# A decoder of four mixers in one kernel: gate columns by one product per row block, one weight chunk converted in row halves, the last addition and store in two pieces

### What does this kernel compute?

```python
def rms_norm_2(x, g):
    xf = x.astype(jnp.float32)
    y = xf * lax.rsqrt(jnp.mean(xf * xf, axis=-1, keepdims=True) + EPS)
    return (y * g.astype(jnp.float32)).astype(x.dtype)
...
def gdn_mixer(h, w_in, conv_w, a_log, dt_bias, o_norm, w_out):
    B, L, _ = h.shape
    W, H = GDN_WIDTH, GDN_HEADS
    proj = h @ w_in
    qkv, z, a, b = jnp.split(proj, [3 * W, 4 * W, 4 * W + H], axis=-1)
...
    beta = jax.nn.sigmoid(b.astype(jnp.float32))
    g = -jnp.exp(a_log.astype(jnp.float32)) * jax.nn.softplus(a.astype(jnp.float32) + dt_bias.astype(jnp.float32))
    o = chunk_gated_delta_rule(q, k, v, g, beta)
    o = rms_norm_2(o, o_norm) * jax.nn.silu(z.reshape(B, L, H, GDN_DV))
    return o.reshape(B, L, W) @ w_out

def shared_kv(h, kv_norm, kv_w, kv_forget_bias, kv_k_norm):
    B, L, _ = h.shape
    u = rms_norm_2(h, kv_norm)
    k, v, f = jnp.split(u @ kv_w, [FOX_WIDTH, 2 * FOX_WIDTH], axis=-1)
...
    log_f = jax.nn.log_sigmoid(f.astype(jnp.float32) + kv_forget_bias.astype(jnp.float32))
    c = jnp.cumsum(log_f, axis=1)
    return k, v, c
...
def fox_mixer(h, k, v, c, w_in, q_norm, w_out):
...
    o = fox_attention(q, k, v, c)
    o = o * jax.nn.silu(z.reshape(B, L, FOX_HEADS, HEAD_DIM))
    return o.reshape(B, L, FOX_WIDTH) @ w_out
...
    h = x
    for layer in range(DEPTH):
        if layer < N_A_LAYERS:
            y = gdn_mixer(rms_norm_2(h, gdn_pre_norm[i]), ...)
            h = h + rms_norm_2(y, gdn_post_norm[i])
        else:
            if layer == N_A_LAYERS:
                k_sh, v_sh, c_sh = shared_kv(h, kv_norm, kv_w, kv_forget_bias, kv_k_norm)
            y = fox_mixer(rms_norm_2(h, fox_pre_norm[i]), k_sh, v_sh, c_sh, ...)
            h = h + rms_norm_2(y, fox_post_norm[i])
```

### What does the change do?

- The gate chunks keep their high and low parts side by side in one buffer (`packed`): per row block, the weights of one product are [high | low], 32 or 16 columns wide, and the moving data are both parts of the activations, 512 columns. One product per row block replaces three of 256 columns. The result lies in twice as many rows and columns, and holds low by low too.
- VectorE copies one half of the columns to SBUF and adds the other; the turn of the rows (`few_T`) is a product with a 0/1 matrix that also adds the two row halves, instead of a transpose.
- Chunk 116 is converted in two row halves on ScalarE and VectorE (`hi_rows`, `lo_rows`), and TensorE waits for the first half before its first quarter, for the second before its second.
- The last addition and its store are made in two pieces of 256 columns.
- The lists of the three engines around chunks 115 to 127 are reordered.

```diff
@@ -283,6 +283,7 @@
         LO = [(s_lod, c + 1) for c in range(NC)]
 
         FIRST = {2: 1, 3: 1, 4: 0}
+        SPLIT = 116
 
         def wv(buf, c):
             n = CHUNKS[c]["a"] * CHUNKS[c]["b"]
@@ -290,6 +291,10 @@
 
         def wk(buf, c):
             return wv(buf, c).rearrange("p (k n) -> p k n", k=CHUNKS[c]["a"])
+
+        def packed(c):
+            d = CHUNKS[c]
+            return whi[c % RING][:, 0:2 * d["a"] * d["b"]].rearrange("p (k n) -> p k n", k=d["a"])
 
 
 
@@ -525,6 +530,11 @@
                 if c < 2 and q == 0:
                     if c == 1:
                         L.wait_ge(s_l0, 4)
+                elif c == SPLIT:
+                    if q == 0:
+                        L.wait_ge(s_l0, 8)
+                    elif q == 1:
+                        L.wait_ge(*LO[c])
                 elif 2 <= c < 5 and q % 2 == 0:
                     L.wait_ge(*((s_l0, c + 3) if q == 0 else LO[c]))
                 elif q == (1 if kind == "uq" else 0):
@@ -674,18 +684,16 @@
                     if q % 2 == 0:
                         tok = None
                 elif kind == "few":
-                    n = d["b"]
+                    n = 2 * d["b"]
                     if q == 0:
                         ring(("few", d["i"]), s_fwd, d["i"] + 1)
-                    o = P[bank["few", d["i"]]][0:n, 0:256]
+                    o = P[bank["few", d["i"]]][0:n, :]
                     for k in (2 * q, 2 * q + 1):
                         if stage == "fox":
                             x_ready_kv(k // 2, 1)
                         else:
                             x_ready(stage, k // 2)
-                        mm(o, wh[:, k, :], xh[:, k, :], k == 0)
-                        mm(o, wh[:, k, :], xl[:, k, :], False)
-                        tok = mm(o, wl[:, k, :], xh[:, k, :], False)
+                        tok = mm(o, packed(c)[:, k, :], xpair[:, k, :], k == 0)
                     if q % 2 == 0:
                         tok = None
                 if kind == "in" and q % 2 == 0:
@@ -797,10 +805,12 @@
 
             def few_T(i):
                 n, buf = ((16, rT), (8, cT_))[i]
+                L.wait_ge(s_idr, 1)
                 L.wait_ge(s_fwd, i + 1)
                 b = ring(("fwt", i), s_fx if i else s_few, 1)
                 for t in range(2):
-                    ins = eng.transpose(P[b][:, n * t:n * t + n], buf[0:n, 128 * t:128 * t + 128], ident[0:n, 0:n])
+                    both = pick[0:2 * n, 16 * i:16 * i + n].bitcast(F32)
+                    ins = mm(P[b][:, n * t:n * t + n], buf[0:2 * n, 128 * t:128 * t + 128], both, True)
                 ins.then_inc(s_fwt, 1)
 
             def bias_mm(q_):
@@ -1354,7 +1364,7 @@
             to(116, 1)
             turn_xf(1, 0)
             turn_xf(1, 1)
-            to(115, 2)
+            to(115, 3)
             turn_xf(1, 2)
             turn_xf(1, 3)
             to(120, 1)
@@ -1364,14 +1374,14 @@
             c_mm()
             to(122, 0)
             c_T()
-            to(122, 3)
+            to(122, 1)
             c_bc(0)
             c_bc(1)
             c_bc(2)
             c_bc(3)
-            to(123, 3)
+            to(124, 0)
             qk_T("fox", "k0", 0)
-            to(124, 0)
+            to(124, 1)
             qk_T("fox", "k0", 1)
             to(126, 1)
             qk_T("fox", "q0", 0)
@@ -1443,6 +1453,11 @@
                 L.wait_ge(*((s_row, 16) if ch is None else (s_r0[ch], 16)))
                 act(whi[c][:, a:a + n], raw[c][:, a:a + n], ACT.Copy).then_inc(s_h0, 1)
 
+            def hi_few(c):
+                L.wait_ge(s_raw[c % RING], 16 * (c // RING + 1))
+                L.wait_ge(s_w, full(c - RING))
+                act(packed(c)[:, :, 0:CHUNKS[c]["b"]], wk(raw, c), ACT.Copy).then_inc(s_hi, 1)
+
             def hi_columns(c, ch):
                 L.wait_ge(s_raw[c % RING], 16 * (c // RING + 1))
                 if c >= RING:
@@ -1450,6 +1465,11 @@
                 n = CHUNKS[c]["b"] // 2
                 a = n * ch
                 act(wk(whi, c)[:, :, a:a + n], wk(raw, c)[:, :, a:a + n], ACT.Copy).then_inc(s_h0 if ch == FIRST[c] else s_hi, 1)
+
+            def hi_rows(c, k):
+                L.wait_ge(s_raw[c % RING], 16 * (c // RING + 1))
+                L.wait_ge(s_w, full(c - RING))
+                act(wk(whi, c)[:, 2 * k:2 * k + 2, :], wk(raw, c)[:, 2 * k:2 * k + 2, :], ACT.Copy).then_inc(s_h0 if k == 0 else s_hi, 1)
 
             def hi_second(c):
                 L.wait_ge(s_raw[c], 16)
@@ -2144,7 +2164,7 @@
             xhi("gdn", 0)
             xhi("gdn", 1)
             hi(95)
-            hi(96)
+            hi_few(96)
             squares("gdn")
             xhi("gdn", 2)
             xhi("gdn", 3)
@@ -2295,41 +2315,42 @@
             post_square("gdn", 2)
             xhi_kv(0, 0)
             xhi_kv(0, 1)
-            hi(116)
+            hi_rows(116, 0)
+            hi_rows(116, 1)
             post_square("gdn", 3)
             xhi_kv(0, 2)
             xhi_kv(0, 3)
             rsq("gdn_y1")
+            hi(117)
             xhi_kv(1, 0)
             xhi_kv(1, 1)
             xhi_kv(1, 2)
             xhi_kv(1, 3)
-            hi(117)
             hi(118)
-            squares_f(0)
+            hi_few(119)
             xhi("fox", 0)
-            squares_f(1)
             xhi("fox", 1)
             xhi("fox", 2)
+            squares_f(0)
+            squares_f(1)
+            rsq("fox_x")
             xhi("fox", 3)
-            hi(119)
-            rsq("fox_x")
             hi(120)
             token_major("fox", 0)
+            hi(121)
             token_major("fox", 1)
-            hi(121)
-            hi(122)
             head_squares("fox", "k0")
             forget_exp()
             forget_ln()
             rsq("fox_k0")
+            hi(122)
             hi(123)
             hi(124)
             table("silu_and_others")
+            hi(125)
+            fz_silu(0)
+            hi(126)
             qk_copy("fox", "k0", 0)
-            hi(125)
-            hi(126)
-            fz_silu(0)
             fz_silu(1)
             table("natural_log_exp_and_others")
             hi(127)
@@ -2422,12 +2443,22 @@
                 L.wait_ge(s_h0, 4 if ch is None else ch + 2)
                 tt(wlo[c][:, a:a + n], raw[c][:, a:a + n], whi[c][:, a:a + n], ALU.subtract).then_inc(s_l0, 1)
 
+            def lo_few(c):
+                n = CHUNKS[c]["b"]
+                L.wait_ge(s_hi, c + 1)
+                tt(packed(c)[:, :, n:2 * n], wk(raw, c), packed(c)[:, :, 0:n], ALU.subtract).then_inc(s_lod, 1)
+
             def lo_columns(c, ch):
                 L.wait_ge(*((s_h0, c + 3) if ch == FIRST[c] else (s_hi, c + 1)))
                 n = CHUNKS[c]["b"] // 2
                 a = n * ch
                 tt(wk(wlo, c)[:, :, a:a + n], wk(raw, c)[:, :, a:a + n], wk(whi, c)[:, :, a:a + n],
                    ALU.subtract).then_inc(s_l0 if ch == FIRST[c] else s_lod, 1)
+
+            def lo_rows(c, k):
+                L.wait_ge(*((s_h0, 8) if k == 0 else (s_hi, c + 1)))
+                tt(wk(wlo, c)[:, 2 * k:2 * k + 2, :], wk(raw, c)[:, 2 * k:2 * k + 2, :], wk(whi, c)[:, 2 * k:2 * k + 2, :],
+                   ALU.subtract).then_inc(s_l0 if k == 0 else s_lod, 1)
 
             def lo_second(c):
                 L.wait_ge(s_hi, c + 1)
@@ -2789,7 +2820,10 @@
                 n, buf = ((16, rT), (8, cT_))[i]
                 c = next(x for x, d in enumerate(CHUNKS) if d["kind"] == "few" and d["i"] == i)
                 L.wait_ge(s_w, full(c))
-                copy(buf[0:n, :], P[bank["few", i]][0:n, 0:256]).then_inc(s_fwd, 1)
+                o = P[bank["few", i]]
+                L.step(copy(buf[0:2 * n, :], o[0:2 * n, 0:256]))
+                L.settle()
+                tt(buf[0:2 * n, :], o[0:2 * n, 256:512], buf[0:2 * n, :], ALU.add).then_inc(s_fwd, 1)
 
             def across_copy(i):
                 L.wait_ge(s_act_, i + 1)
@@ -3021,12 +3055,13 @@
                 sv = YSS[stage]
                 stt(RT[f"{stage}_y{t}"][0], sv[:, 2 * t:2 * t + 1], EPS, sv[:, 2 * t + 1:2 * t + 2], ALU.add, ALU.add).then_inc(s_rm, 1)
 
-            def post_add(stage, t, ch):
+            def post_add(stage, t, ch, part=None):
                 rsq_done(f"{stage}_y{t}")
                 L.wait_ge(s_yg, (0 if stage == "gdn" else 4) + 2 * t + ch + 1)
                 w = RT[f"{stage}_y{t}"][5]
-                xs = X[:, t, 512 * ch:512 * ch + 512]
-                stt(xs, view(2048 + 512 * (2 * t + ch), 512), w[:, 0:1], xs, ALU.mult, ALU.add).then_inc(s_res, 1)
+                a, n = (0, 512) if part is None else (256 * part, 256)
+                xs = X[:, t, 512 * ch + a:512 * ch + a + n]
+                stt(xs, view(2048 + 512 * (2 * t + ch) + a, n), w[:, 0:1], xs, ALU.mult, ALU.add).then_inc(s_res, 1)
 
             def z_scale(g, hf):
                 c = C0["fox"] + 2 * g + 6
@@ -3411,7 +3446,7 @@
             xlo("gdn", 1)
             residual("mlp1", 1)
             lo(95)
-            lo(96)
```

(42 more changed lines are left out.)

### What did one profiled run look like?

How to read it: one execution, slowest core, us unless ns; L and a number is a source line. 1 busy time by engine, 2 the same in 40 slices (tenths; PEclk the granted TensorE clock), 3 DMA queues, 4 the chain that set the end, 5 groups by cost and what they waited for, 6 DMA issues and landing times.

```text
span 895.6 us, 13095 instructions
## 1 busy us (share of the span) xinstructions
PE 883.9 (99%) x5259; PEld 769.1 (86%) x5259; DVE 631.7 (71%) x1043; ACT 523.8 (58%) x854; POOL 40.8 (5%) x72
## 2 busy tenths in 40 slices
PE   8999999999999999999999999999999999999997
PEld 8878888888888888888888888999989987898885
DVE  6897876766575666567656556679899867676774
ACT  6998444453454677645444434466556755838782
POOL 0151000000000000000000000000014310000000
PEclk9999999999999999999999999999999999999999
DMA  8622545554745454346555654555241312654511
GB/s 308 243 94 64 207 160 209 183 180 158 247 167 172 158 185 150 136 143 242 180 191 181 218 195 155 152 180 185 56 183 48 120 47 60 225 198 155 188 49 48
DMA packets 60733, 143.75 MB, mean 161 GB/s; under 512 B 4480, under 2 KB 6400, under 8 KB 60672
## 3 DMA queue, kind: packets, MB, share of 16 engines
q1 hardware_dynamic: 60672, 142.91, 46.1%
HBM read 141.85 MB, written 1.05 MB: 160 GB/s over the span
## 4 chain that ended last, share of the span: by engine, by line
PE 95%; DVE 2%; ACT 1%; DMA 1%; issue 0%; SPq 0%; DVEq 0%; ACTq 0%
PE ps L504 90%; PE ps L512 5%; DMA raw<-mla_w_in_dram 1%; ACT arena L1429 1%; DVE wlo L2404 1%; ACT whi L1429 0%; DVE arena_r L2404 0%; DVE arena L2404 0%; DVE sub L2404 0%; ACT xhl L1429 0%; DVE X L2410 0%; DVE xhl L2410 0%; ACT L1432 0%; DVE st L2410 0%; SPq L3770 0%
## 5 line engine op out<-in xcount | busy, mean ns | idle before, releaser
L2404 DVE TENSOR_TENSOR wlo<-raw,whi 128x2048 fp32r<-128x2048 f32 (+5 forms) x142 | 300.5, 2123 | 110.2 <-ACT whi L1429 109.9
L1429 ACT ACTIVATE whi<-raw 128x2048 fp32r<-128x2048 f32 (+5 forms) x142 | 251.9, 1782 | 157.7 <-PE ps L504 143.0
L504 PE MATMUL ps<-xhl,whi 128*128 128x512 f32 (+3 forms) x928 | 215.7, 345 | 0.0
L504 PE MATMUL ps<-whi,xhl 128*128 128x512 f32 (+2 forms) x528 | 166.9, 384 | 1.8 <-issue 0.9
L504 PE MATMUL ps<-whi,oth 128*128 128x512 f32 x416 | 165.2, 397 | 0.0
L504 PEld LDWEIGHTS ps<-xhl,whi 128*128 128x128 f32 (+2 forms) x928 | 151.0, 187 | 13.7 <-DVE xhl L2410 0.2
L504 PE MATMUL ps<-whi,otl 128*128 128x512 f32 x416 | 162.4, 390 | 0.0
L504 PE MATMUL ps<-wlo,oth 128*128 128x512 f32 x416 | 162.2, 390 | 0.0
L504 PE MATMUL ps<-xhl,wlo 128*128 128x256 f32 x720 | 140.1, 281 | 0.0
L504 PEld LDWEIGHTS ps<-xhl,wlo 128*128 128x128 f32 x720 | 116.7, 187 | 11.2
L504 PEld LDWEIGHTS ps<-whi,xhl 128*128 128x128 f32 x528 | 98.0, 188 | 19.6 <-issue 1.9
(11 more groups left out here) (145 smaller groups left out, 829.0 us busy)
## 6 DMA issues: line engine op xcount, KB each, us to landing
raw<-mlp_w_in_dram SPq DMA_DIRECT2D x32, 1024.0 KB, 5.3
raw<-mlp_w_out_dram SPq DMA_DIRECT2D x32, 1024.0 KB, 4.9
raw<-gdn_w_in_dram SPq DMA_DIRECT2D x16, 1024.0 KB, 5.3
raw<-moba_w_qkv_dram SPq DMA_DIRECT2D x12, 1024.0 KB, 5.2
raw<-kv_w_dram SPq DMA_DIRECT2D x8, 1024.0 KB, 5.3
raw<-fox_w_in_dram SPq DMA_DIRECT2D x8, 1024.0 KB, 5.1
raw<-mla_w_o_dram SPq DMA_DIRECT2D x4, 1024.0 KB, 4.9
raw<-moba_w_o_dram SPq DMA_DIRECT2D x4, 1024.0 KB, 5.9
```

Source lines behind the costliest of these rows:

```text
L504: return eng.matmul(o, l, r, start=start, stop=True, skip_group_check=True)
L1429: return eng.activation(o, i, f, **kw)
L2404: return eng.tensor_tensor(o, a, b, f)
```

### How fast was the old version?

| | before |
|---|---|
| median of 3 timed runs | 898.26 us (898.23 to 898.54) |
| profiled execution: its own time, its span | 897.4 us, 895.6 us |
| TensorE (PE) busy, share of the span | 883.9 us, 99% |
| VectorE (DVE) busy | 631.7 us, 71% |
| ScalarE (ACT) busy | 523.8 us, 58% |
| chain that ended last, by engine | PE 95%, DVE 2%, ACT 1%, DMA 1% |
| granted TensorE clock in all 40 slices | 9 tenths or more of full speed |
| ACT busy from 764 to 776 us | 11.00 of 12 us |
| gate products, chunk 96: 24 of 256 columns | mean 276 ns |
| gate products, chunk 119: 24 of 256 columns | mean 277 ns |
| one DVE step of 128 x 256, three operands | 0.48 us |
| transposes of the gate rows (L803), each | 202 to 229 ns |
| landing of a 256 KB store of the result | 2.0 to 2.1 us |

### What happened to the run time?

The kernel needs nearly the same time, 0.21% less.

The changed kernel takes 896.19 us (median of 17 runs) where the kernel before, beside it, takes 898.06 us: a ratio of 0.9979, 95% interval 0.9973 to 0.9986, so it is about 1.9 us faster (1.3 to 2.4 by the interval). The profiled execution has a span of 894.3 us, 1.3 us shorter.

What follows compares the result with a forecast made beforehand. The prediction took TensorE, busy 99% of the span, to set the time. Gate products -1.84, turns +0.1 and the gap -0.4 gave -2.1 us, so 896.1 us, range 895.3 to 896.9.

Steps and rivals of the forecast that it cites:

- shorter gate products: Both gate blocks: eight products of 512 columns replace 24 of 256, saving 0.92 us each, 1.84 us together.
- dearer turns: Turn of the gate rows in both blocks: a plain product with twice the contraction rows adds 0.1 us of TensorE.
- the gap at chunk 116: TensorE idles 0.50 us up to 758.92; converting chunk 116 in halves covers this and saves 0.4 us.
- the tail: Last addition in two pieces ends some 0.15 us later, last store lands about as much sooner: counted as zero.
- mere shift of work: Reordering near chunk 116 shifts work between engines that have room; no time of its own in the sum.
- What was feared: TensorE waits for high and low parts after chunk 116 or the gate rows' longer path: 898.5 us; slower had chance 0.03.

### Why was the prediction right?

The prediction said 896.1 us by a sum of -2.1 us: shorter gate products -1.84, dearer turns +0.1, the gap at chunk 116 -0.4, the tail nothing. Measured were 896.19 us and a ratio to the kernel before of 0.9979 (0.9973 to 0.9986), so about 1.9 us faster. The bound was right: TensorE is busy 99% of the span in both traces. Two of the four terms were mis-sized, the turns by 0.54 us and the gap by 0.24 us, and their errors partly cancel; that the forecast meets the median within 0.1 us is luck, as the pieces of the two traces, from the first gate product on, add up to -1.50 us. The prediction gave 0.65 to a gain of more than 0.2%; the interval, 0.14 to 0.27%, lies on both sides of that line, so a gain is shown, but not one above 0.2%.

**The main cause** is TensorE time taken from the gate columns and from the gap at chunk 116, in nearly equal thirds: 0.58 us at each gate block and 0.64 us at chunk 116, between the same instructions of the two traces, 1.80 us together. With the gate columns alone put back, both gate pieces came back (+0.57 and +0.59 us) and the kernel took 897.26 us; with chunk 116 alone converted whole again, only that piece came back (+0.69 us) and the kernel took 897.03 us. The intervals of the times overlap; it is the pieces that tell these kernels apart. Outside these pieces the new order of the lists and the split of the tail take 0.15 us back.

**The gate products: right.** The prediction priced them by the distance of starts, 24 products in 2.74 us and eight of 512 columns at 0.22 to 0.23 us each, so 0.92 us saved per block. The eight took 1.85 us in both blocks, and 0.87 us was saved in the first and 0.89 us in the second. The Trainium skill, "TensorE: Matmul & The Clock Gate", section "LDWEIGHTS (loading the stationary operand)", says that the time of a weight load goes with the number of weight columns and not with the rows. By that rule the narrow weights of the gate columns cost little to load, and the trace agrees: loads of 128 rows by 8 or 16 columns took 0.09 us, by 32 columns 0.11 us, by 128 columns 0.19 us. The loads of 16 and 32 columns stayed hidden: the products went on at 0.23 us.

**The turn of the gate rows: the term that was mis-sized.** The prediction allowed 0.1 us of TensorE for both turns when transposes became plain float32 products. The turns went from 0.22 us to 0.54 us each, so +0.64 us for both. Each product of 16 or 32 rows by 8 or 16 columns shows up as two matmuls and two weight loads, about 0.27 us, where a transpose shows one of each, about 0.11 us. With the turn done by transposes, leaving out the rows of the low weights, it took 0.21 to 0.22 us again, although the copy and addition of VectorE ahead of it stayed: the cost is that of the float32 product, not of a late input. Nor is it the doubled rows: the turn of 32 rows took as long as that of 16, and 16 rows had been turned in 0.22 us before. The Trainium skill, "FP8 and Floating Point Precision", section "TensorE Precision Notes", says that a true float32 product takes four passes through the array. This trace has two matmul records for each such product; that it is more than one, as the page has it, the trace bears out, the number four no row here shows. The prediction looked at the size of the product and not at its kind, though the trace of the kernel before had the price. There, three plain float32 products of 128 rows by 8 columns show six matmuls and take 0.59 us:

```profile
791.10 0.73 PE L504 MATMUL ps<-st,cst 128*128 128x8 f32 x6
791.69 0.36 PE L504 MATMUL ps<-oth,whi 128*128 128x256 f32 x1
```

At 0.20 us each, two such products for each turn come to 0.4 us where the transposes took 0.22: an estimate of +0.4 us for both turns, not +0.1.

**The gap at chunk 116: right in mechanism, too small in size.** The prediction said that the low part of chunk 116 on VectorE delays the low part of the activations behind it, and that TensorE waits for that. It took 0.50 us from the idle time in brackets in front of the first product of the chunk, and then 0.4 us as the saving. Between the same instructions of the two traces it was 0.64 us. The idle time counts from the modelled end of the matmul before it, and matmuls overlap: the distance of starts across the gap was 0.88 us (758.04 to 758.92), the pace is 0.23 us, so the gap was 0.65 us. The halves moved the end of the low part from 2.76 to 2.00 us behind TensorE's first product of chunk 115 (758.19 against 755.43, and 757.20 against 755.20), so 0.76 us sooner, which covers it. The prediction called the halves the cause and the new order a mere shift of work among engines with room. With the three lists in their old order and chunk 116 in halves the kernel had the same ratio, 0.9979, and the stretch was 0.76 us shorter than before; with the new order and chunk 116 whole the gap was back. So the halves are the cause, and the new order is not quite neutral: it costs 0.12 us in this stretch and 0.08 us behind the second gate block.

**The tail: close to right.** The prediction had the second piece of the last addition 0.15 us later and its store sooner by as much, so nothing. The addition ended 0.13 us later, but the issue of the last store started 0.19 us later and the store landed only 0.1 us faster (1.9 against 2.0 us), so from the last product to the end it is 6.34 us with the split and 6.28 with the addition and store in one piece again.

**What was feared did not come.** The prediction named waits on high and low parts behind the shortened stretches as the way to a slower kernel. From the second gate block's turn to the last product the trace has 105.61 us against 105.53, with no wait of TensorE, and the 0.08 us are gone with the old order of the lists. Near the first gate block it was close: with both turns by transposes, a further 0.32 us of TensorE was saved there and all given back some 37 us later at the sums of squares, so the whole kernel took 895.85 us, and not some 895.5 us that two full savings would give.

**What stays open.** Between 638 and 752 us the trace is 0.15 us longer after than before, with no change there: 113.65 us against 113.51, and 113.56 to 113.65 in the other traces. It is spread over the stretch, and why the kernel before has the shortest is not known. Why the new order costs 0.12 and 0.08 us was not looked into. The span of the profiled execution shrank by 1.3 us only, as 0.2 us of start-up scatter is in it as well.

### What carries over to other kernels?

On a kernel bound by TensorE, price a product and a gap by the distance of starts, not by its duration or by the idle time in brackets; here the latter gave 0.50 us where 0.65 were lost. When several narrow products share a moving operand, set their weights side by side: 24 products of 256 columns became eight of 512 and a third of the time went, until the float32 product that folds the result took a third of the gain back. Before a small product replaces a transpose, look at what a product of the same type costs elsewhere in the trace. Before counting a saving at a stage twice, look at how far the other engines are from being the bound there.

### What did the runs show of the hardware?

- A float32 product of 16 rows and 8 columns that is no transpose shows two weight loads and two matmuls, and costs TensorE 0.27 us at its pace; a transpose of the same data 0.11 us.
- Two additions of 128 x 512 took 1.41 us, and 1.54 us with the second one in two pieces. A last store of half the bytes landed in 1.9 us where one of 256 KB took 2.0, while issuing such a store took 0.41 to 0.45 us where one of 256 KB took 0.33; the span ended 0.06 us later.
- The first products vary by up to 1.1 us from one trace to the next (first gate product between 581.31 and 582.39 us), with waits on ScalarE of 0.2 to 1.25 us in the first 22 us. An effect of half a microsecond is found only by cutting the trace into pieces.
